# A routed expert FFN behind a token mixer: last turns reordered, one weight load moved, and the final gather, sum and normalisation rebuilt

### Which function is being tuned?

```python
h = layer_norm(DEEPNORM_ALPHA * h + mix, ln1_g[l], ln1_b[l])
ffn = moe_ffn(h, ...)          # per token: sum over its 4 experts of gate * expert(h)
h = layer_norm(DEEPNORM_ALPHA * h + ffn, ln2_g[l], ln2_b[l])
...
def expert_block(args):
    xb, e = args
    hb = xb @ w_e1[e] + b_e1[e]                    # 1024 -> 2048
    return clamped_swiglu(hb) @ w_e2[e] + b_e2[e]  # 1024 -> 1024
y = jnp.zeros((T, D), x.dtype).at[row_tok].add(y_rows * row_gate[:, None])
```

### What was edited?

It has three parts, in one diff.

- The load of the second expert's fourth W1 pair moves from before the first expert's spare pairs to behind them (they wait for the first gather).
- The last two turns are taken out of the loops. W1 pairs 0 and 1 of the last expert are loaded and used, then the W2 of the expert before it, then pairs 2 and 3, then the last W2. VectorE takes the second-last turn's result before it does the last turn's SwiGLU.
- `expert_rows` is read by SP behind the last weight, without the last turn's rows: their places are filled with zeros near the start of the turns. PE sums scaled input (product with the identity), the rows read (products with 128 x 32 matrices `row_gate` that hold the gates) and the last turn's rows, which stay on the chip: 16 copies of 32 x 256 bring them into place (`yL`), and a 128 x 512 matrix `slot_gate` selects and weighs them. The gates go through HBM to get into these layouts. The sum stays in PSUM, from where VectorE normalises it; stores are halved.

```diff
@@ sync
             load_w2(0, 0, first=True)
-            load_pair(1, 3)
             sp.wait_ge(x1_ready, NT)
             load_spare(2)
...
             sp.wait_ge(xg_landed, 16)
             load_spare(3)
             load_spare(1)
+            load_pair(1, 3)
             sp.wait_ge(w1_used, 1)
             load_pair(1, 0)
...
-            with sp.Fori(1, n_it - 1) as it:
+            with sp.Fori(1, n_it - 2) as it:
                 load_w1(it + 1, sp.snap((it + 1) % E))
                 load_w2(it, sp.snap(it % E))
+            for k in range(PAIRS):
+                if k == PAIRS // 2:
+                    load_w2(n_it - 2, E - 2)
+                sp.wait_ge(w1_used, n_it * PAIRS + (k + 1 - 2 * PAIRS))
+                load_pair(E - 1, k)
             load_w2(n_it - 1, E - 1)
+            sp.wait_ge(last_zeroed, 16 * NB)
             for i in range(NT):
-                sp.wait_ge(out_ready, i + 1)
-                sp.dma_start(out_rows[P * i:P * (i + 1), :], X0v[:, i, :]).then_inc(out_stored, 16)
+                if i == 0:
+                    sp.wait_ge(y_stored, n_it * (16 * NB) - 16 * NB)
+                if i >= NT // 2:
+                    sp.wait_ge(w1_used, n_it * PAIRS + (i + 1 - PAIRS))
+                sp.dma_start(yg[:, NT * i:NT * (i + 1), :],
+                             y_rows[TOPK * P * i:TOPK * P * (i + 1), :].rearrange("(j p) n -> p j n", p=P)).then_inc(yg_landed[i], 16)
+            for i in range(NT):
+                for n in range(D // BANK):
+                    sp.wait_ge(out_ready, 2 * i + n + 1)
+                    sp.dma_start(out_rows[P * i:P * (i + 1), BANK * n:BANK * (n + 1)], X0v[:, i, BANK * n:BANK * (n + 1)]).then_inc(out_stored, 16)
@@ gpsimd
             gather(2)
+            step(nc.gpsimd.iota(token_row, pattern=[[1, S]], base=0, channel_multiplier=0, allow_small_or_imprecise_dtypes=True))
...
+            nc.gpsimd.tensor_copy(last_slot, slot_table[:, bass.ds(n_it * NB - NB, NB)]).then_inc(last_slots, 1)
+            pool.wait_ge(last_slots, 1)
+            own_wait()
+            for b in range(NB):
+                pool.indirect_dma_start(out=y_quarters, out_offset=bass.IndirectOffsetOnAxis(ap=last_slot[:, b:b + 1], axis=0),
+                                        in_=no_rows, in_offset=None,
+                                        bounds_check=S * TOPK * CG - 1, oob_is_err=False).then_inc(last_zeroed, 16)
             with pool.Fori(1, n_it - 2) as it:
                 gather(it + 2)
                 scatter(it)
+            pool.wait_ge(late_consts, 1)
+            pool.wait_ge(last_rows, 1)
+            pool.wait_ge(gates_stored, 32)
+            pool.indirect_dma_start(out=last_gate, out_offset=None, in_=gate_of_row,
+                                    in_offset=bass.IndirectOffsetOnAxis(ap=last_row, axis=0),
+                                    bounds_check=S * TOPK - 1, oob_is_err=False).then_inc(last_gates, 16)
             scatter(n_it - 2)
             scatter(n_it - 1)
-            scatter(n_it)
-            pool.wait_ge(x1_scaled, 1)
-            pool.wait_ge(diags_ready, TOPK * NT)
-            def add_first(i):
-                pool.wait_ge(yg_front[i], 16)
-                row = yg[:, i, 0, :]
-                step(nc.gpsimd.tensor_scalar(row, row, gatew[:, TOPK * i:TOPK * i + 1], None, ALU.mult))
-                nc.gpsimd.tensor_tensor(X0v[:, i, :], X0v[:, i, :], row, ALU.add).then_inc(first_added, 1)
...
@@ scalar
+            act.wait_ge(gates_ready, 1)
+            act.dma_start(gates_dram.rearrange("(i p) k -> p i k", p=P), cut(gatew, 0, NT, TOPK)).then_inc(gates_stored, 16)
+            act.dma_start(main_dram.rearrange("(i p) k -> p i k", p=P), cut(main_gate, 0, NT, TOPK)).then_inc(gates_stored, 16)
...
+            with act.Fori(1, E // 4) as it:
+                turn(it)
+            act.wait_ge(gates_stored, 32)
+            act.dma_start(main_rows.rearrange("p (j a) -> p j a", a=1),
+                          main_dram.rearrange("(j t) (k a) -> (t k) j a", t=TB, a=1), allow_slow_non_contiguous=True).then_inc(main_landed, 16)
+            with act.Fori(E // 4, n_it) as it:
+                turn(it)
             act.wait_ge(b1_landed, n_it * 16 + 16)
-            act.wait_ge(w2_used, n_it * W2_UNITS)
-            act.wait_ge(y_stored, n_it * (16 * NB))
-            for i in range(NT):
-                act.dma_start(yg[:, i, 0:2], y_dram[P * i:P * (i + 1), 0:2]).then_inc(yg_front[i], 16)
-                act.dma_start(yg[:, i, 2:4], y_dram[P * i:P * (i + 1), 2:4]).then_inc(yg_back[i], 16)
+            act.wait_ge(y_ready, n_it + 1)
+            for g in range(2, CG):
+                for b in range(NB):
+                    act.activation(yL[TB * b:TB * (b + 1), g, :], yS[TB * g:TB * (g + 1), b, :], ACT.Copy).then_inc(late_moved, 1)
...
@@ vector
-            for n in range(TOPK * NT):
-                i, k = n // TOPK, n % TOPK
-                nc.vector.tensor_scalar(gate_diag[:, n, :], ident[:], gw[:, i, k:k + 1], None, ALU.mult).then_inc(diags_ready, 1)
+            gates_of_late_rows()
...
+            late_selections()
+            spread_b2(n_it - 1)
+            take_y(n_it - 1)
             spread_b1(n_it)
             swiglu(n_it)
             turn_a(n_it, into=last_aT)
-            spread_b2(n_it - 1)
-            take_y(n_it - 1)
             spread_b2(n_it)
             take_y(n_it)
+            dve.wait_ge(y_ready, n_it + 1)
+            move_late_rows(0)
+            move_late_rows(1)
...
+            def late_selections():
+                dve.wait_ge(late_consts, 1)
+                dve.wait_ge(main_landed, 16)
+                for j in range(NQ):
+                    nc.vector.tensor_scalar(row_gate[:, j, :], fourth, main_rows[:, j:j + 1], None, ALU.mult).then_inc(row_gates, 1)
+                dve.wait_ge(last_rows, 1)
+                dve.wait_ge(last_gates, 16)
+                nc.vector.tensor_scalar(slot_gate, token_row, last_token, last_gate, ALU.is_equal, ALU.mult).then_inc(slot_gates, 1)
...
-            def norm_2_statistics(i):
-                t = X0v[:, i, :]
+            def norm_2_center(i):
                 s0 = 16 * i
-                dve.wait_ge(first_added, i + 1)
+                b = SUM_AT[i]
+                dve.wait_ge(combined, i + 1)
                 for n in range(D // BANK):
-                    dve.wait_ge(combined, 2 * i + n + 1)
-                    half = t[:, BANK * n:BANK * (n + 1)]
-                    nc.vector.tensor_tensor(half, half, ps[:, 2 * i + n, :], ALU.add).then_inc(combined_read, 1)
-                    dve.wait_ge(combined_read, 2 * i + n + 1)
-                    piece_statistics(NORM2 + i, n, half)
+                    piece_statistics(NORM2 + i, n, ps[:, b + n, :])
...
+                for n in range(D // BANK):
+                    t = X0v[:, i, BANK * n:BANK * (n + 1)]
+                    nc.vector.scalar_tensor_tensor(out=t, in0=t, scalar=y, in1=bias[:, BANK * n:BANK * (n + 1)], op0=ALU.mult, op1=ALU.add).then_inc(out_ready, 1)
...
@@ tensor
-            with pe.Fori(1, n_it) as it:
+            with pe.Fori(1, n_it - 1) as it:
...
+            fc1_rows(n_it, last_blocks, 0)
+            fc1_rows(n_it, last_blocks, 2)
+            pe.wait_ge(aT_turned, n_it - 1)
+            pe.wait_ge(y_ready, n_it - 1)
+            fc2(n_it - 1, fore_blocks)
+            fc1_rows(n_it, last_blocks, 4)
+            fc1_rows(n_it, last_blocks, 6)
...
+            def residual(i):
+                for n in range(D // BANK):
+                    mm(ps[:, SUM_AT[i] + n, :], ident[:], X0v[:, i, BANK * n:BANK * (n + 1)], start=True, stop=False, skip_group_check=True)
+            def late_rows(i):
+                for n in range(D // BANK):
+                    last = mm(ps[:, SUM_AT[i] + n, :], slot_gate[:, P * i:P * (i + 1)], yL[:, 2 * n:2 * n + 2, :].rearrange("p g n -> p (g n)"),
+                              start=False, stop=True, skip_group_check=True)
+                last.then_inc(combined, 1)
+            def main_rows_of(i):
+                pe.wait_ge(yg_landed[i], 16)
+                for n in range(D // BANK):
+                    for c in range(CG):
+                        j = CG * i + c
+                        mm(ps[TB * c:TB * (c + 1), SUM_AT[i] + n, :], row_gate[:, j, :], yg[:, j, BANK * n:BANK * (n + 1)],
+                           start=False, stop=False, skip_group_check=True)
+            pe.wait_ge(x1_scaled, 1)
+            residual(2)
+            pe.wait_ge(h_read, n_it)
+            residual(0)
+            residual(1)
             pe.wait_ge(aT_turned, n_it)
             pe.wait_ge(y_ready, n_it)
             fc2(n_it, last_blocks, acts=last_aT)
...
+            pe.wait_ge(row_gates, NQ)
+            pe.wait_ge(slot_gates, 1)
+            main_rows_of(0)
+            main_rows_of(1)
+            pe.wait_ge(late_moved, CG * NB)
+            late_rows(0)
+            late_rows(1)
+            residual(3)
+            main_rows_of(2)
+            late_rows(2)
```

(122 more changed lines are left out.)

6 lines of the change are left out of this document (1 added, 5 removed).

### Where does the old version spend its time?

How to read it: one execution, slowest core, us unless ns; L and a number is a source line. 1 busy time by engine, 2 the same in 40 slices (tenths; PEclk the granted TensorE clock), 3 DMA queues, 4 the chain that set the end, 5 groups by cost and what they waited for, 6 DMA issues and landing times.

```text
span 1618.9 us, 28900 instructions
## 1 busy us (share of the span) xinstructions
PE 1438.6 (89%) x12008; PEld 637.6 (39%) x12009; DVE 606.3 (37%) x1049; ACT 141.2 (9%) x227; POOL 347.5 (21%) x390
## 2 busy tenths in 40 slices
PE   7999999999999988989987687897799999999745
PEld 6744444444444643333322222332233333344222
DVE  5034344210003645434434533443443354334326
ACT  4011322110000010000000000000000000000001
POOL 1060000000000022422322332332233233223225
PEclk9999999999999999999999999999999999999997
DMA  5522100163114389999999999999999999999946
GB/s 188 182 85 73 51 1 0 46 194 91 46 46 169 121 321 415 420 423 423 421 423 424 421 422 424 422 421 422 424 422 421 424 423 421 423 402 423 425 161 255
DMA packets 94327, 474.32 MB, mean 293 GB/s; under 512 B 15022, under 2 KB 60854, under 8 KB 68696
## 3 DMA queue, kind: packets, MB, share of 16 engines
q1 hardware_dynamic: 79520, 445.09, 68.1%
q0 software_dynamic: 12240, 16.86, 2.9%
q10 hardware_dynamic: 2536, 11.94, 1.9%
HBM read 469.59 MB, written 20.97 MB: 303 GB/s over the span
## 4 chain that ended last, share of the span: by engine, by line
PE 62%; DMA 31%; DVE 3%; issue 2%; ACT 1%; POOL 0%; SPq 0%; DVEq 0%; POOLq 0%; ACTq 0%
DMA big<-in_w_e 30%; PE ps L1554 19%; PE ps L1580 10%; PE ps L1407 7%; PE ps L1328 5%; PE ps L1437 3%; PE ps L1465 3%; PE ps L1289 3%; PE ps L1421 3%; PE ps L1415 1%; PE ps L1356 1%; PE ps L1374 1%; PE ps L1645 0%; DMA rest<-x_rows,P 0%; PE ps L1481 0%
## 5 line engine op out<-in xcount | busy, mean ns | idle before, releaser
L1554 PE MATMUL ps<-big,rest 128*32 128x512 f32 x5024 | 562.4, 597 | 90.2 <-DMA big<-in_w_e 83.5
L1554 PEld LDWEIGHTS ps<-big,rest 128*32 128x32 f32 x5024 | 159.3, 110 | 479.7 <-issue 478.8
L1580 PE MATMUL ps<-big,rest 128*32 128x256 f32 x5120 | 287.2, 380 | 36.5 <-DMA big<-in_w_e 31.6
L1580 PEld LDWEIGHTS ps<-big,rest 128*32 128x32 f32 x5120 | 166.3, 110 | 166.9 <-issue 43.4
L1164 DVE MEMSET stat<- 128x1 f32 x31 | 1.8, 59 | 490.7 <-PE ps L1554 490.7
L621 POOL DMA_INDIRECT rest<-x_rows,idx x124 | 151.4, 1221 | 58.3 <-issue 31.9
L633 POOL DMA_INDIRECT expert_rows<-rest,slot x128 | 126.6, 989 | 61.4 <-issue 33.2
L805 ACT ACTIVATE rest<-rest 128x1024 f32<-128x1024 f32 x32 | 33.9, 1060 | 919.3 <-DVE rest L1147 919.3
L617 POOL COPY idx<-P 128x4 uint32 (+1 forms) x31 | 5.8, 186 | 469.8 <-DVE rest L1165 461.4
L1328 PE MATMUL ps<-big,rest 128*128 128x512 f32 x192 | 82.8, 593 | 2.8 <-ACT big L683 2.8
L1165 DVE STREAM_TRANSPOSE rest<-rest 128x1024 f32<-128x1024 f32 x31 | 64.4, 2077 | 11.1 <-issue 11.1
(11 more groups left out here) (237 smaller groups left out, 1098.0 us busy)
## 6 DMA issues: line engine op xcount, KB each, us to landing
big<-in_w_e SPq DMA_DIRECT2D x189, 2048.0 KB, 25.4
rest<-in_w_in SPq DMA_DIRECT2D x14, 1024.0 KB, 5.2
big<-expert_rows ACTq DMA_DIRECT2D x8, 1024.0 KB, 11.9
gate_area<-in_w_in SPq DMA_DIRECT2D x8, 512.0 KB, 5.4
rest<-in_w_in SPq DMA_DIRECT2D x8, 512.0 KB, 4.6
big<-in_w_out SPq DMA_DIRECT2D x1, 4096.0 KB, 13.2
X<-in_x SPq DMA_DIRECT2D x4, 512.0 KB, 9.5
gate_area<-in_w_branch_mlstm SPq DMA_DIRECT2D x4, 512.0 KB, 6.4
```

Source lines behind the costliest of these rows:

```text
L1554: last = mm(ps[TB * g:TB * (g + 1), h0 + b, :], rows[:, k, b, :], w1, start=(k == 0), stop=(k == end))
L1580: last = mm(ps[TB * g:TB * (g + 1), 4 + b // 2, YW * (b % 2):YW * (b % 2 + 1)], acts[:, k, b, :], W2[:, k, YW * g:YW * (g + 1)], start=(fi ...
```

### How long did it take before?

| what | value |
|---|---|
| time, median of 3 runs | 1624.73 us (1623.63 to 1625.05) |
| the profiled execution's own time | 1620.66 us |
| its span | 1618.9 us |
| PE busy | 1438.6 us (89%) |
| VectorE, GpSimd, ScalarE busy | 606.3, 347.5, 141.2 us |
| chain that ended last | PE 62%, DMA 31%, VectorE 3% |
| DMA, slices 17 to 37 of 40 (40.5 us each) | 402 to 425 GB/s, most of them 421 to 424 |
| DMA, slices 38 to 40 | 425, 161, 255 GB/s |
| software queue (GpSimd's) | 12240 packets, 2.9% of 16 engines' span |

### What was predicted before the run?

The weight stream was taken to set when the last turn can begin. The end was to come 24 us earlier, near 1595 us; less the costs, 20 us in sum: 1605 us, 8 times in 10 between 1599 and 1613 us.

### What happened to the run time?

About level: a run takes 0.25% less time than it did.

| kernel | median (range) | ratio to the kernel before (95% interval) |
|---|---|---|
| before, run beside it | 1623.63 us (1619.94 to 1625.05) | |
| changed | 1618.21 us (1615.62 to 1619.63) | 0.9975 (0.9964 to 0.9985) |

The change made the kernel 5.4 us faster, not 20 us. The two profiled executions lie nearer to each other (1620.66 and 1619.63 us), so their spans differ by only 1.1 us; that can be laid out exactly. 1.4 us of drift stand before the change acts (the last tile behind the mixer begins at 555.94 and 557.35 us). From there to the second product of the third-last turn, which begins at 1515.55 us before and at 1526.75 us after, the changed kernel loses 9.8 us more, and from that product to the end it gains 12.3 us (103.35 against 91.05 us).

What follows compares the result with a forecast made beforehand.

Steps and rivals of the forecast that it cites:

- the rebuilt end: Behind the last weight: selection about 1.3 us, four tiles of 5.3 us instead of 6.2, last store 3.1 us.
- bias, copies and selection: Behind the last second product: bias 1.5 us, eight small copies about 3 us, selection about 1.3 us.
- The tiny packets: Some 3,200 tiny packets put at 2 us; 12 us at the software queue's 61 ns per packet.
- The prediction's other side: Tiny packets stall the full stream far beyond 12 us, late selection on the path: 1630 us; chance of slower 0.03.
- The interleaved turns: Last two turns: interleaving keeps the weight stream full at 421 GB/s, last weight near 1555 instead of 1564 us.
- The rows: Read of 8 MB, 20 us, streams right behind the last weight instead of from 1577 us; last quarter near 1576 us.
- The last pair: Last W1 pair of the last turn landed near 1545 us, its product then taking 3.7 us.
- The second product of the last turn: On PE behind the turned activations: 128 matmuls taking 7.3 us.
- The moved pair: At the start: gather lands 3 us earlier, but second expert's first pair queues behind 5 us; about 1 us lost.
- 4 us lost elsewhere: Costs set against the end's gain: zeros 1.2 us, tiny packets 2 us, second expert's first pair about 1 us.

### Why was the prediction wrong?

The change was forecast to bring 20 us (1605 us, between 1599 and 1613 us); it brought 5.4 us. What made the kernel faster is the rebuilt end, some 21 us on the traces, about as forecast. The step that failed is the reordering of the last two turns: it was to bring the last weight 9 us earlier and with it the last bias addition 3.4 us earlier, but that addition came 8.7 us later (61.4 us behind the beginning of the second product of the third-last turn, where it was 52.7 us). Of the 12.1 us between, 6.4 us are the last W1 pair, which the new order loads late, and 5.4 us the last second product, beside which the rows now stream. Beside that step, a small read of gates, put at 2 us together with other tiny transfers, cost 8.5 us on the traces. These two are the main causes of the small gain.

**What made the kernel faster: the rebuilt end.** The last turn's rows stay on the chip instead of being scattered to HBM and read back with all others. From the end of the last bias addition to the first tile's statistics it took 18.6 us before and takes 5.6 us now. Sums left in PSUM make a tile 5.05 instead of 6.2 us. From the first tile's start to the last one's end 27.8 us became 20.3 us; some 3 us of that difference are slower steps in the first two tiles before, while GpSimd was busy too (a scaling took 2.03 and 1.72 us there and 1.27 us in the other two). Both gains were forecast about so (5.3 us per tile, about 6 us of bias, copies and selection). With the shorter last store these are some 21 us. They are read from the two traces; no run takes the rebuilt end out alone. The rest of the account is what took them back.

**The tiny packets: forecast 2 us, measured 8.5 us for the read of the gates alone, and not by their own time.** They were priced as a share of the DMA engines, 12 us at most. By that measure they were cheap: ScalarE's queue used 1.5% of the engines' time while the read of 2048 elements of 4 bytes was under way. But this read took 78.6 us in front of the next expert's bias on the same queue; VectorE stood for 45 us, PE for 20 us, and the weight stream fell to 80 GB/s for 10 us. At the bias additions of the same turns the changed kernel lagged 2.7 us behind the kernel before ahead of this read and 11.2 us after it. Cutting the read into eight pieces, a turn apart, with nothing else changed, took the kernel from 1618.2 to 1611.6 us. The price to work out was the time to landing, and what stands behind it in the queue. The prediction's other side, 1630 us, named a long stall by these packets, but as a load on the full stream and together with a late selection on the path; the stream stayed at 419 GB/s during the read, and the selection was not on the path.

In those 80 us the engines moved 2083 packets of ScalarE's queue, and 1982 packets of 16 KB of the weights (of all 5049 packets, 3067 were under 8 KB). That is nearly one for one. If the elements are spread evenly, 128 on each of 16 engines in 78.6 us are 0.61 us each, about the time of a weight packet of 16 KB at 26 GB/s per engine (0.63 us). The Trainium skill, page DMA: Bandwidth & Descriptors, section Queues, rings and completion order, says that each DMA engine takes turns between the queues that have work, packet by packet. The two counts fit that, though they are totals and do not show the order. The Trainium skill, page DMA: Bandwidth & Descriptors, section Rules for kernel authors, says that a non-contiguous last dimension becomes one descriptor per element. The 2083 packets of 0.02 MB on this queue agree.

**The interleaved turns: forecast 9 us earlier for the last weight and 3.4 us for the last bias addition, measured 1.1 us earlier for the one and 8.7 us later for the other.** Both are counted from the beginning of the second product of the third-last turn (1515.55 us before, 1526.75 us after). This is the step that failed. It took the low DMA rate behind 1530 us (258 GB/s) for an empty queue that the new order would fill. Stretches of 2 us of the kernel before (length, busy us by engine, PE clock, DMA share, GB/s) show something else:

```profile
1538.00:1540.00 2.00, 1.76 (x20) 0.28 (x8) 0.00 (x0) 0.00 (x0) 0.00 (x0) 1.00 0.87 361
1540.00:1542.00 2.00, 0.33 (x4) 0.17 (x8) 0.00 (x0) 0.00 (x0) 0.00 (x0) 1.00 0.38 164
...
1544.00:1546.00 2.00, 1.34 (x19) 0.17 (x9) 0.63 (x1) 0.00 (x0) 0.00 (x0) 1.00 0.19 82
...
1548.00:1550.00 2.00, 1.63 (x32) 0.72 (x24) 1.93 (x3) 0.41 (x1) 0.00 (x0) 1.00 0.09 36
```

Both units of the second-last W2 were issued by 1527 us and landed only at 1546 and 1551 us, while the share fell step by step: work was queued all the time, but fewer and fewer engines had any. A mean share of 0.38 would be about 6 of 16 engines, 0.09 one or two. The trace also keeps the sixteen times at which a transfer raises its semaphore. Of the first of these units nine came by 1535.15 us, and the other seven one by one from 1537.08 to 1545.92 us, read here as one for each engine. It is so within the full stream too: of a unit issued at 1495.27 us nine came by 1510.27 us and the last at 1520.40 us. So part of the time is a tail of the slowest engines, which an order of loads does not remove. Which engines lag, and why, stays open.

The new order did fill the stretch that the forecast pointed at. In the 20 us in which the kernel before moved 258 GB/s, counted from the same product (1541.2 to 1561.2 us in the changed kernel), it moved 416 GB/s. But in the 14 us behind them it moved 186 GB/s instead of 312, and over the whole way from that product to the last weight 335 instead of 325. Part of that is the tail again, between 1566 and 1574 us, and until 1573.90 us no rows were queued behind it:

```profile
1566.00:1568.00 2.00, 2.00 (x15) 0.68 (x8) 0.99 (x1) 0.00 (x0) 0.11 (x1) 1.00 0.56 218
1568.00:1570.00 2.00, 0.86 (x3) 0.03 (x1) 1.97 (x3) 1.01 (x1) 0.00 (x0) 1.00 0.20 84
...
1572.00:1574.00 2.00, 1.85 (x5) 0.54 (x3) 1.92 (x4) 0.00 (x0) 0.00 (x0) 1.00 0.04 18
```

And the last turn's whole path hangs on the last W1 pair, which the new order makes late. It puts the second-last W2 ahead of the last two pairs in SP's queue, and the buffer of the second W2 unit was free only when the product from 1526.75 us ended. So SP issued the last two pairs at 1537.91 and 1538.38 us, though PE had done with their buffers by 1525.7 us. They were issued 11.2 and 11.6 us behind the beginning of that product; with the last turns back in the loops it was 6.4 and 0.8 us ahead of it. The last pair was forecast near 1545 us and landed at 1562.6 us, of which 11.2 us are the later start of the whole end and 6.4 us this step.

The rows were the other half of this step. The forecast let them stream right behind the last weight, from about 1555 us, 39.5 us behind the product. But they can be read only when the second-last turn's scatter has landed, and SP waited 14.8 us for that and issued them at 1573.90 us, 47.2 us behind it. Their second quarter landed at 1588.24 us, about when the last bias addition ended (1589.38 us). So neither the pair nor the rows alone would have given the forecast first sum. Putting the last turns back in the loops brought the last bias addition 9.5 us earlier again (51.9 instead of 61.4 us behind the same product), yet the total stayed at 1619.3 us: the rows were read 48.9 us behind the product, and they then bound the end. With the gates in eight pieces, and the first tile no longer waiting for the second quarter of those rows, the kernel without interleaving took 1609.3 us, the interleaved one with eight pieces 1611.6 us, with overlapping intervals. That the interleaving is worth 9 us is ruled out by this; which order is better is not settled.

**The second product of the last turn: forecast 7.3 us, measured 12.4 us.** The rows now stream while it runs. PE stood for 3.0 us in the middle for nothing that the trace names. The granted clock of the changed kernel was 1.00 in the gap and 0.50 (1.2 GHz) at 1584 to 1586 us, behind it:

```profile
1580.00:1582.00 2.00, 0.00 (x0) 0.00 (x0) 0.00 (x0) 0.00 (x0) 0.00 (x0) 1.00 1.02 406
1582.00:1584.00 2.00, 1.30 (x25) 0.94 (x28) 0.00 (x0) 0.00 (x0) 0.00 (x0) 1.00 1.03 416
1584.00:1586.00 2.00, 2.00 (x24) 1.36 (x20) 0.00 (x0) 0.00 (x0) 0.00 (x0) 0.50 1.00 410
```

With the read of the rows held back until the last bias addition, in one run, the gap was gone and the product took 8.0 us. That the rows cause the gap is shown by this, and three kernels with the rows on the way have it. That PE waits for its instructions is not shown: in all three a packet of 16 KB on the instruction queue lies inside the gap and ends 1.2 to 1.4 us before PE goes on, but the trace does not say which engine it is for.

**The moved pair: forecast 1 us lost, no difference in the one run that bears on it.** With the second expert's fourth W1 pair loaded behind the first gather instead of ahead of it, the gather left the chain of waits, as forecast, and the second expert's first pair landed later, as forecast; with the pair back at its old place alone the kernel took 1617.5 us in one run, against 1618.2 us.

**The sum.** Forecast: 24 us from the end, 4 us lost elsewhere. Measured on the two traces: 12.3 us from the end (21 us from the rebuilt sum and normalisation, 8.7 us given back by the later last bias addition), 9.8 us lost ahead of it (8.5 us by the gates' read, 1.3 us before it), and 1.4 us of drift. So the first tile's sum came 68.3 us behind the beginning of the second product of the third-last turn, where it was 72.5 us and was forecast at 54.8 us. Of the 13.5 us between, 6.4 us are the last pair, 5.4 us the last second product with the wait behind it, and 1.3 us the copies and the selection.

### What carries over to other kernels?

Price a small scattered read by its time to landing beside a full stream (here about one packet of it for one large one), and look at what waits behind it in the same queue; cut it up, or put it where nothing follows. Before an order of loads is changed to fill a "dry" stretch, look whether transfers issued earlier are still under way in it: here a share that fell in steps was a tail, and not only an empty queue. Ask which transfer the last chain of products hangs on: a load that still waits for its buffer, put ahead of that one in the same queue, lengthens the path. And ask for every path into the first sum what else it waits for: here the rows waited for a scatter that the forecast had left out.

### What did the hardware show that was not expected?

- A transfer of 8 KB in 2048 elements took 78.6 us beside a stream of 419 GB/s, 0.61 us per element and engine if spread evenly, and cost the stream itself almost nothing (1.5% of the engines' time); 256 elements took 15.2 us.
- At the end of a full stream the mean DMA share falls over some 10 us (0.87, 0.38, 0.19, 0.09) while two transfers of 2 MB are not complete: they landed 24.7 and 24.5 us after they were issued. In the full stream such transfers take as long (25.4 us by the median), and the last of the sixteen semaphore updates of one came 10 us behind the ninth there too.
- PE lost 3.0 us in the middle of a product, with its operands landed, when 8 MB were on the way on all DMA engines, and nothing when they were not.
